# A weight stream in seven transfers of one tile a turn, or in three of three, two and two tiles

### What is the reference?

```python
def moe_swiglu(h, w_router, w_gate, w_up, w_down):
    logits = (h @ w_router).astype(jnp.float32)
    top_val, top_idx = lax.top_k(logits, TOP_K)            # 2 of 8
    top_w = jax.nn.softmax(top_val, axis=-1)
    gates = jnp.sum(jax.nn.one_hot(top_idx, N_EXPERTS, dtype=jnp.float32) * top_w[..., None], axis=-2)
    out = jnp.zeros_like(h)
    for e in range(N_EXPERTS):
        y = swiglu(h, w_gate[e], w_up[e], w_down[e])       # (silu(h @ w_gate) * (h @ w_up)) @ w_down
        out = out + gates[..., e:e + 1].astype(h.dtype) * y
    return out

def reference(x, ...):
    x = first_block(x, ...)     # GLA, SwiGLU, stick-breaking attention, moe_swiglu
    return second_block(x, ...) # gated delta rule and gMLP, latent attention, conv_ffn, twice
```

### What does the change do?

A turn's seven tiles come in three transfers: buffers 0 to 2, 3 and 4, 5 and 6. The host lays each such group of tiles out so that the rows of one partition follow each other, which makes a row of 24 or 16 KB where it was 8 KB. One semaphore stands for each transfer, so a tile counts as landed when its whole group has; and a group is loaded when the last of its tiles' buffers has been freed. The tiles left over behind the last whole turn come in one transfer. A branch that takes over where an expert has more tokens than its buffers hold reads its tiles from the new layout one by one; it isn't taken with these inputs.

```diff
+TRANSFERS = ((0, 3), (3, 5), (5, 7))
...
-        landed = [sem(f"landed{i}") for i in range(RING)]
+        transfer_in = [sem(f"transfer_in{i}") for i in range(len(TRANSFERS))]
+        landed = [transfer_in[i] for i, (a, b) in enumerate(TRANSFERS) for _ in range(a, b)]
...
+        def together(at, m):
+
+            return stream[bass.ds(at, m)].rearrange("m p n -> (m p n)").rearrange("(p m n) -> p m n", p=P, m=m)
...
-            for t in range(RING):
-                sp.dma_start(ring[:, t, :], stream[t]).then_inc(landed[t], 16)
+            for i, (a, b) in enumerate(TRANSFERS):
+                sp.dma_start(ring[:, a:b, :], together(a, b - a)).then_inc(transfer_in[i], 16)
...
             with sp.Fori(first, end) as turn:
-                for s in range(RING):
-
-                    sp.wait_ge(tile_used.sem, turn * RING + (s - RING + 1))
-                    sp.dma_start(ring[:, s, :], stream[turn * RING + s]).then_inc(landed[s], 16)
+                for i, (a, b) in enumerate(TRANSFERS):
+
+                    sp.wait_ge(tile_used.sem, turn * RING + (b - RING))
+                    sp.dma_start(ring[:, a:b, :], together(turn * RING + a, b - a)).then_inc(transfer_in[i], 16)
...
             load_turns(sp, moe_turn, n_tiles // RING)
-            for t in range(n_tiles // RING * RING, n_tiles):
-                sp.wait_ge(tile_used.sem, t - RING + 1)
-                sp.dma_start(ring[:, t % RING, :], stream[t]).then_inc(landed[t % RING], 16)
+            whole_turns = n_tiles // RING * RING
+            rest_of = n_tiles - whole_turns
+            sp.wait_ge(tile_used.sem, n_tiles - RING)
+            sp.dma_start(ring[:, 0:rest_of, :], together(whole_turns, rest_of)).then_inc(transfer_in[0], 16)
...
-    return np.stack(tiles)
+    out = np.stack(tiles)
+    for turn in range(0, len(tiles), RING):
+        for a, b in TRANSFERS:
+            part = out[turn + a:turn + b]
+            if len(part) > 1:
+                part[:] = part.transpose(1, 0, 2).reshape(part.shape)
+    return out
```

More of the change, by code:

```diff
@@ L2068, in _ @@
                         sp.wait_ge(d.sem, main_end[d])
[L2069 to L2073, removed]
+                with sp.Fori(0, EXPERTS * per // (2 * RING)) as i:
+                    for s in range(2 * RING):
+                        a, b = next(ab for ab in TRANSFERS if ab[0] <= (moe_t0 + s) % RING < ab[1])
+                        place_in = (moe_t0 + s) % RING - a
+                        whole_ = together(i * (2 * RING) + (moe_t0 + s - place_in), b - a)
+                        sp.wait_ge(over_used, i * (2 * RING) + (s + 1))
+                        sp.dma_start(oring[:, s % 2, :], whole_[:, place_in, :]).then_inc(over_landed[s % 2], 16)
         @block.tensor
```

### Where does the old version spend its time?

One profiled execution on the slowest core, in us unless ns is written; L12 is line 12 of the kernel. 1 busy time (PEld: TensorE's weight loads), 2 busy tenths in 40 slices (PEclk: granted clock), 3 DMA queues, 4 the chain that ended last, 5 costly groups with the idle time before them and its releaser, 6 DMA issues. The chain is left out here.

```text
span 2841.2 us, 73535 instructions
## 1 busy us (share of the span) xinstructions
PE 2646.2 (93%) x32426; PEld 2076.1 (73%) x32426; DVE 899.5 (32%) x2013; ACT 417.6 (15%) x1077; POOL 88.9 (3%) x138
## 2 busy tenths in 40 slices
PE   8979998988899999999998898989999999898998
PEld 4848857658899899899897445874888744545983
DVE  1120052112000000000001323663655676233777
ACT  2010001010000000000001211221222210131330
POOL 0000000000000000000000001220000000000000
PEclk9989999989999999999998899999999999999999
DMA  6973435529899999999993021001222244302441
GB/s 254 361 292 134 154 142 218 232 90 389 345 413 421 410 405 422 410 414 421 413 419 119 30 74 45 3 2 59 75 85 81 87 163 163 119 15 71 152 164 74
DMA packets 81695, 592.38 MB, mean 208 GB/s; under 512 B 9056, under 2 KB 9184, under 8 KB 10336
## 3 DMA queue, kind: packets, MB, share of 16 engines
q1 hardware_dynamic: 81360, 589.51, 52.3%
q10 hardware_dynamic: 144, 0.07, 0.0%
HBM read 588.50 MB, written 1.05 MB: 207 GB/s over the span
## 5 line engine op out<-in xcount | busy, mean ns | idle before, releaser
L1862 PE MATMUL ps<-arena,ring 128*64 128x80 f32 x14336 | 503.6, 233 | 33.3 <-issue 32.3
L1862 PEld LDWEIGHTS ps<-arena,ring 128*64 128x64 f32 x14336 | 499.1, 137 | 37.2 <-issue 35.9
L1126 PE MATMUL ps<-ring,arena 128*128 128x512 f32 x616 | 267.1, 593 | 2.8 <-DVE arena L1151 2.7
L1871 PE MATMUL ps<-arena,ring 128*64 128x80 f32 x7168 | 254.1, 233 | 11.9 <-issue 11.8
L1871 PEld LDWEIGHTS ps<-arena,ring 128*64 128x64 f32 x7168 | 250.1, 137 | 14.7 <-issue 14.4
L1126 PEld LDWEIGHTS ps<-ring,arena 128*128 128x128 f32 x616 | 116.4, 190 | 149.2 <-issue 146.4
L2001 DVE TENSOR_TENSOR arena<-arena,ps 128x80 f32<-128x80 f32 x224 | 53.2, 238 | 471.4 <-ACT arena L1981 471.4
L3222 PE MATMUL ps<-hT,ring 128*128 128x256 f32 (+1 forms) x1056 | 181.0, 328 | 4.1 <-ACT par L3349 2.1
L3222 PEld LDWEIGHTS ps<-hT,ring 128*128 128x128 f32 x1056 | 160.9, 191 | 18.9 <-DVE hT L479 2.2
L1981 ACT ACTIVATE arena<-ps 128x80 f32<-128x80 f32 x224 | 53.2, 238 | 754.5 <-PE ps L1862 754.4
L1010 PE MATMUL ps<-hT,ring 128*128 128x256 f32 (+1 forms) x736 | 152.7, 370 | 2.6 <-ACT hT L482 2.6
(11 more groups left out here) (526 smaller groups left out, 2911.0 us busy)
## 6 DMA issues: line engine op xcount, KB each, us to landing
ring<-in_stream SPq DMA_DIRECT2D x555, 1024.0 KB, 8.2
par<-in_params SPq DMA_DIRECT2D x1, 3397.0 KB, 16.5
h<-in_x SPq DMA_DIRECT2D x2, 512.0 KB, 4.4
cx<-in_ctx SPq DMA_DIRECT2D x2, 512.0 KB, 18.1
out<-h SPq DMA_DIRECT2D x4, 256.0 KB, 2.0
par<-in_params SPq DMA_DIRECT2D x1, 873.0 KB, 6.5
par<-in_params ACTq DMA_DIRECT2D x1, 68.0 KB, 4.1
```

Source lines behind the costliest of these rows:

```text
L1126: last = nc.tensor.matmul(ps[:, SEVEN[name], :], lhs, rhs, start=(i == 0), stop=(i == nk - 1))
L1862: last = nc.tensor.matmul(ps[m:m + 64, up_bank[j], half * P:half * P + CAP], w[:, k, half * P + m:half * P + m + 64], hTe[:, k, :], start= ...
L1871: last = nc.tensor.matmul(ps[m:m + 64, 6 + q // 4, (q % 4) * P:(q % 4) * P + CAP], w[:, j, q * P + m:q * P + m + 64], hid[:, 2 * d + j, :] ...
```

### How long did it take before?

| | |
|---|---|
| median of 3 runs | 2842.26 us (2841.55 to 2844.73) |
| span of the profiled execution | 2841.2 us |
| TensorE matmul busy | 2646.2 us (93%) |
| weight load / VectorE / ScalarE busy | 2076.1 / 899.5 / 417.6 us |
| moved by DMA | 592.38 MB, mean 208 GB/s |
| weight tiles | 555 transfers of 1024 KB, median 8.2 us from issue to landing |
| ahead of them in the queue | two transfers of `x` of 512 KB each and one of parameters of 873 KB |

### Faster or slower?

New time over old: 1.0698, so slower.

The changed kernel takes 3034.26 us (median of 4 runs, 3033.22 to 3045.51) where the kernel before takes 2841.91 us beside it: the ratio is 1.0698, with a 95% interval of 1.0673 to 1.0723. That is 192 us slower, where 28 us were forecast and 58 us at the most.

A forecast was written before the change was run, and what follows sets the result against it. The prediction took the experts, where the change acts hardest, to be bound by the weight stream. From 2842 us it added 36 for pauses, took off 11 for longer rows and added 3 at the start: 2870 us, range 2825 to 2900.

The forecast's parts named there:

- A pause idles the stream: Between an expert's up and down tiles, the held transfer of three stops the stream: 4.5 us per expert, 36 us for eight.
- The five other turns are undisturbed: In an expert's five turns away from the pause, merging costs nothing; longer rows save 1.5 us of their 89 us.
- Other stages are left at nothing: Outside the experts, stages that hold several tiles at once were counted as no change, with a tail upward.
- The longer rows quicken the stream by 1.5%, 11 us: In the experts' undisturbed turns, fewer transfers and longer rows save an estimated 1.5%, 11 us over eight experts.
- The start: At the kernel's start the first product, at 12.94 us before, waits for two more tiles: some 3 us.

### Why was the prediction wrong?

The main cause: the three transfers make buffers come free late and tiles usable late, in groups, and a ring of seven tiles is too short for both with a group of three (a longer ring wasn't tried). The kernel before with only these two waits added, its seven transfers of 1 MB and its rows of 8 KB kept, took 3020.68 us, ratio 1.0629 (1.0586 to 1.0673); the change as a whole took 3034.26 us, 1.0698 (1.0673 to 1.0723). Neither wait does it alone: waiting to load until the group is free cost 1.0111 (1.0088 to 1.0134), waiting to use until the group has landed 1.0215 (1.0196 to 1.0234). The three transfers with the old rows of 8 KB took 3014.14 us, 1.0616 (1.0587 to 1.0644), as the two waits with seven transfers within the intervals: no run shows a cost of merging a transfer by itself.

How it works is read from one group's loop in the experts. A turn is a run of seven tiles; an expert's pause is the 7.2 us that TensorE spends on other work between its up and its down products. At the median of the turns without a pause the transfer of three was held 7.4 us from its landing to the use of its last tile, and was landed again 11.1 us after that. The loop took 18.7 us, and the stream can bring seven tiles in 17.1 us (two tiles landed 4.88 us after the transfer ahead of them). The time is lost at the transfer of three: it was issued when the transfer ahead needed only 2.4 us more, and it landed 8.85 us after that one, where three tiles take 7.3 us at the stream's rate. So the stream idles in ordinary turns too. With two tiles at most in a transfer the hold fell to some 5.4 us and the loop to 17.2 us, the stream's own pace, and that kernel took 2903.35 us, ratio 1.023 (1.0201 to 1.0259).

Now the steps of the prediction, one by one.

- **"A pause idles the stream" was right in kind and too small.** A transfer of three that is used in part holds its buffers through the pause, and the stream runs dry. The prediction put this at 4.5 us for each of eight experts, 36 us (its own terms, 3.6 us and 2 us before a new transfer moves bytes, give 5.6 us; in the trace the first packet moved 0.95 us after the issue). A pause showed 8 us of idle stream: the DMA share was 0.11 and 0.03 in two successive stretches of 4 us, where the kernel before had 1.01 and 1.02. The buffers were held 15.9 us, not 13.8. TensorE had waited 1.5 to 3.5 us for that group and took it up as it landed, and in six of the eight pauses the first tile then took 3.3 to 4.1 us instead of 2.46, with the clock down (a granted clock of 0.57 from 1007 to 1011 us). Eight such pauses make 65 us. Where the pause falls matters less: with the bounds moved so that it fell between two transfers, the stream still idled 5.4 us a pause and the experts gained 17 us (3009.3 us in all), though these bounds also make a second transfer of three in each turn.
- **"The five other turns are undisturbed" failed.** The prediction let the merged transfers cost nothing outside the pause. The other turns idled the stream 5.5 us more in each expert (the mean of its 16 DMA engines), by the loop above. In all it idled 13.6 us in an expert that took 120.9 us, where an expert took 106.5 us before. What the prediction didn't see is that the kernel before lives on stock: TensorE ran four of six turns at 15.5 us, faster than the stream's 17.4 to 17.8, on tiles that had landed during the pauses. With groups of three the stream idles in the pause instead of laying in stock, and each turn pays.
- **"Other stages are left at nothing" failed**, and so did its ground, that elsewhere tiles are used more slowly than they come. They gave 75 of the 192 us. The modulation products take four tiles at once and free them together; their stage lost 28 us, and the DMA share in it fell from 0.93 to 0.73. The down products of the feed-forward layers hold up to four tiles; in all they lost 50 us, 32.8 of it in waits (2.8 to 35.6 us of idle TensorE) and 16.6 in slower products (267.1 to 283.7 us busy). Some came back where tiles are used slowly, 11 us of it right behind the experts. The kernel before already had a DMA share of 0.93 in the modulation stage and a wait of 8.3 us for the stream there, which spoke against the ground.
- **The clock was left out.** In the experts the granted clock was 1.00 before and 0.96 after, as stretches of them ran at the lower of its two levels, 1.2 instead of 2.4 GHz. Of 22 falls to it in the experts 21 came during a wait of 1.5 to 3.6 us or less than 2 us behind one. The busy time of the experts' products rose by 28.8 + 12.0 = 40.8 us, the waits by 74.8 us; together that is nearly all of the 117 us. The slower products free their buffers later in turn. By the Trainium skill, TensorE: Matmul & The Clock Gate, section "What's actually happening", the throttled state is the default and activity lifts it. These rows agree, but a wait doesn't decide it alone: a turn behind 1.68 us of waiting took 17.36 us, one behind 3.52 us took 15.71 us at full clock. How much would be left of the loss at full clock wasn't tried.
- **"The longer rows quicken the stream by 1.5%, 11 us" didn't reach the end.** (1.5% of the 89 us counted for an expert is 1.3 us, not the 1.5 stated; 11 us for eight is right.) An undisturbed packet of 24 KB took 912 ns, three of 8 KB 3 x 309 = 927 ns, so the rate is there. But the mean of a 24 KB packet in the experts was 993 ns, as packets behind an idle stretch ran to over 1.2 us; the first ones behind a pause took some 1.6 us. The three transfers with rows of 8 KB took 3014.14 us, ratio 1.0616 (1.0587 to 1.0644), below the long rows. By the Trainium skill, DMA: Bandwidth & Descriptors, section "Bandwidth", a DMA of 1 MB issued from GpSimd reaches 341 GB/s and one of 16 MB 425, and transfers should be batched to 1 MB or more. Here transfers of 1 MB issued from SyncE, queued behind each other, already ran at 415 GB/s over the experts, and larger ones brought 368.
- **The start was right**: the first product had to wait for two more tiles, 3 us by the forecast and 2.8 measured at the fourth tile.

What stays open: why the packets behind an idle stretch are longer, and why long rows end some 0.8% above short ones; these two were timed on different occasions.

### What carries over to other kernels?

Before transfers of a ring are merged, take one group's loop: from its landing to the use of its last tile, and from there to its next landing. If that is longer than the time in which the stream brings a whole ring, the stream will idle, however good its rate is; here seven buffers bore groups of two in the ordinary turns and not groups of three. A ring also stores the pauses of its consumer, and release and use in groups take that store away; look for the stage that uses tiles faster than they come, for stages that hold several at once, and for what a short wait then does to TensorE's clock.

### What did the runs show of the hardware?

Fewer and longer packets didn't make the stream faster where it was kept short of work: 331 ns for 8 KB in a packet of 24 KB at the mean (993 ns), 319 ns in packets of 8 KB under the same two waits, though the undisturbed packets stand the other way round, 304 and 309 ns. And waits of up to 3.6 us, 118.9 us in all, were enough to lower the granted clock of TensorE over the experts to 0.96; waits of up to 1.9 us, 44.1 us in all, had left it at 1.00.
